# Large loads of one transformer-style layer cut into pieces and issued in another order

## The edit

All x tiles of a block are loaded by `load_x`, two blocks ahead of use, apart from `prep_vec`. In the attention stage the bias table and the mask are issued first, then the context part of keys and values, then keys, queries and values in four pieces each, and each matmul waits for its own piece. In the first MLP pass the six pieces of `w_up` are issued pair by pair with a semaphore for each pair, and each matmul waits for its own pair.

```diff
+        def load_x(bi):
+            j, nt, isctx = blocks[bi]
+            for i in range(nt):
+                t = j * 4 + i
+                xt, xdeps, xs = xring.get()
+                tk_ld = P.dma("sync", xt, tile_src(t), s_x[xs], deps=xdeps)
+                x_of[t] = (xt, xs, tk_ld)
+
         def prep_vec(bi):
             j, nt, isctx = blocks[bi]
             for i in range(nt):
                 t = j * 4 + i
-                xt, xdeps, xs = xring.get()
-                tk_ld = P.dma("sync", xt, tile_src(t), s_x[xs], deps=xdeps)
+                xt, xs, tk_ld = x_of.pop(t)
...
+        load_x(0)
+        load_x(1)
         prep_vec(0)
         prep_pe(0)
         for bi in range(nb):
+            if bi + 2 < nb:
+                load_x(bi + 2)
             if bi + 1 < nb:
                 prep_vec(bi + 1)
             fm(bi)
...
-        tk_k = P.dma("sync", kna_sb[:, :, :], kna_d[:, :, :].rearrange("c p n -> p c n"))
-        P.dma("sync", vna_sb[:, 0:17, :], vsrc[:, 0:17, :], "ld_c")
-        tk_v = P.dma("sync", vna_sb[:, 17:34, :], vsrc[:, 17:34, :], "ld_c")
-        tk_q = P.dma("sync", qna_sb[:, :, :], qna_d[:, :, :].rearrange("c p n -> p c n"))
         tk_b = P.dma("sync", btab[:, :, :, :].rearrange("p e h q -> p (e h q)"), rpbg_d[:, :])
         tk_m = P.dma("sync", mneg[:, :, :].rearrange("p e q -> p (e q)"), cst2_d[:, o2:o2 + n2])
+        tk_kp[4] = P.dma("sync", kna_sb[:, :, N:NT], ksrc[:, :, N:NT])
+        tk_vp[4] = P.dma("sync", vna_sb[:, 32:34, :], vsrc[:, 32:34, :])
+        for pc in range(4):
+            tk_kp[pc] = P.dma("sync", kna_sb[:, :, pc * 1024:(pc + 1) * 1024], ksrc[:, :, pc * 1024:(pc + 1) * 1024])
+            tk_qp[pc] = P.dma("sync", qna_sb[:, :, pc * 1024:(pc + 1) * 1024], qsrc[:, :, pc * 1024:(pc + 1) * 1024])
+            tk_vp[pc] = P.dma("sync", vna_sb[:, pc * 8:(pc + 1) * 8, :], vsrc[:, pc * 8:(pc + 1) * 8, :])
...
-                          deps=[tk_k, tk_q] + pdeps, inc=(hh == 3))
+                          deps=[tk_kp[kt // 8], tk_qp[qt // 8]] + pdeps, inc=(hh == 3))
...
-                          deps=[tk_e, tk_v] + odeps, inc=(hh == 3))
+                          deps=[tk_e, tk_vp[kt // 8]] + odeps, inc=(hh == 3))
...
-                for part in range(2):
-                    c0 = part * DFF + pas_ * 11 * 128
-                    for cb in range(0, 11 * 128, 512):
-                        w_ = min(512, 11 * 128 - cb)
+                for pi, cb in enumerate(range(0, 11 * 128, 512)):
+                    w_ = min(512, 11 * 128 - cb)
+                    for part in range(2):
+                        c0 = part * DFF + pas_ * 11 * 128
                         tk_ = P.dma("gpsimd", dst[:, :, part * 1408 + cb:part * 1408 + cb + w_],
-                                    w_up_d[:, c0 + cb:c0 + cb + w_].rearrange("(k p) n -> p k n", p=128), s_w4[pas_])
+                                    w_up_d[:, c0 + cb:c0 + cb + w_].rearrange("(k p) n -> p k n", p=128), sems[pi])
...
-                                      hb[:, k, :], start=(k == 0), stop=(k == 7), deps=[tk1, tk_w4] + pd, inc=(k == 7))
+                                      hb[:, k, :], start=(k == 0), stop=(k == 7), deps=[tk1, tk_w4p[fp // 4]] + pd, inc=(k == 7))
```

More of the change, by code:

```diff
@@ L495, in tile_src @@
             return ctx_d[(t - 32) * 128:(t - 31) * 128, :]
-        def prep_vec(bi):
+        x_of = {}
+        def load_x(bi):
             j, nt, isctx = blocks[bi]
@@ L502, in prep_vec @@
                 tk_ld = P.dma("sync", xt, tile_src(t), s_x[xs], deps=xdeps)
+                x_of[t] = (xt, xs, tk_ld)
+        def prep_vec(bi):
+            j, nt, isctx = blocks[bi]
+            for i in range(nt):
+                t = j * 4 + i
+                xt, xs, tk_ld = x_of.pop(t)
                 tk_ss = P.act(junk[:, :], xt, AF.Square, accum_out=ssA[:, t:t + 1], deps=[tk_ld])
@@ L688, in build @@
         onaT_all = es.enter_context(nc.sbuf_tensor("t_onaT", [128, 2, 512], BF16))
-        tk_k = P.dma("sync", kna_sb[:, :, :], kna_d[:, :, :].rearrange("c p n -> p c n"))
         vsrc = vna_d[:, :].rearrange("(t p) e -> p t e", p=128)
-        P.dma("sync", vna_sb[:, 0:17, :], vsrc[:, 0:17, :], "ld_c")
-        tk_v = P.dma("sync", vna_sb[:, 17:34, :], vsrc[:, 17:34, :], "ld_c")
-        tk_q = P.dma("sync", qna_sb[:, :, :], qna_d[:, :, :].rearrange("c p n -> p c n"))
+        ksrc = kna_d[:, :, :].rearrange("c p n -> p c n")
+        qsrc = qna_d[:, :, :].rearrange("c p n -> p c n")
         tk_b = P.dma("sync", btab[:, :, :, :].rearrange("p e h q -> p (e h q)"), rpbg_d[:, :])
@@ L696, in build @@
         tk_m = P.dma("sync", mneg[:, :, :].rearrange("p e q -> p (e q)"), cst2_d[:, o2:o2 + n2])
+        tk_kp, tk_vp, tk_qp = {}, {}, {}
+        tk_kp[4] = P.dma("sync", kna_sb[:, :, N:NT], ksrc[:, :, N:NT])
[4 more added lines that the diff above has]
+            tk_vp[pc] = P.dma("sync", vna_sb[:, pc * 8:(pc + 1) * 8, :], vsrc[:, pc * 8:(pc + 1) * 8, :])
         tk_bt = None
@@ L1275, in build, with load_wu @@
                 junk4 = T_("junk4", [128, 1024], BF16)
-            def load_wu(dst, pas_):
-                tk_ = None
-                for part in range(2):
-                    c0 = part * DFF + pas_ * 11 * 128
-                    for cb in range(0, 11 * 128, 512):
-                        w_ = min(512, 11 * 128 - cb)
+            def load_wu(dst, pas_, sems):
+                toks_ = []
+                for pi, cb in enumerate(range(0, 11 * 128, 512)):
+                    w_ = min(512, 11 * 128 - cb)
+                    tk_ = None
+                    for part in range(2):
+                        c0 = part * DFF + pas_ * 11 * 128
                         tk_ = P.dma("gpsimd", dst[:, :, part * 1408 + cb:part * 1408 + cb + w_],
-                                    w_up_d[:, c0 + cb:c0 + cb + w_].rearrange("(k p) n -> p k n", p=128), s_w4[pas_])
-                return tk_
+                                    w_up_d[:, c0 + cb:c0 + cb + w_].rearrange("(k p) n -> p k n", p=128), sems[pi])
+                    toks_.append(tk_)
+                return toks_
             if pas == 0:
-                s_w4 = [P.newsem(), P.newsem()]
-                tk_w4 = load_wu(wu, 0)
-                tk_w4n = load_wu(wu_n, 1)
+                s_w4a = [P.newsem(), P.newsem(), P.newsem()]
+                s_w4b = P.newsem()
+                tk_w4p = load_wu(wu, 0, s_w4a)
+                tk_w4 = tk_w4p[-1]
+                tk_w4n = load_wu(wu_n, 1, [s_w4b] * 3)[-1]
                 for cb in range(2):
                     tk_w4n = P.dma("gpsimd", wd_n[:, :, cb * 512:(cb + 1) * 512],
-                                   w_down_d[:, cb * 512:(cb + 1) * 512].rearrange("(k p) n -> p k n", p=128), s_w4[1])
+                                   w_down_d[:, cb * 512:(cb + 1) * 512].rearrange("(k p) n -> p k n", p=128), s_w4b)
             else:
                 tk_w4 = tk_w4n
+                tk_w4p = [tk_w4n] * 3
             h2bring = Ring([h2b_all[:, i, :].rearrange("p (k n) -> p k n", k=8) for i in range(2)])
```

## The program it belongs to

```python
# per sample: x (4096, 1024), ctx (256, 1024); D_FF = 2816
hx = modulate(rmsnorm(x, norm1_g), sh1, sc1)           # hc the same for ctx
(xq, xk, xv, xrq, xrk, xrv, xrg, xga, xgb) = split(hx @ w_in)
o_na  = neighbourhood_attention(xq, xk, xv, ck, cv, rpb)   # 8 heads of 64, window 8 x 16, plus all context keys
o_ret = bi_retention(rope2d(xrq), rope2d(xrk), xrv, ...)   # 4 heads, chunks of 128, both directions
x = x + g1 * (sigmoid(xga) * (o_na @ w_proj_na) + sigmoid(xgb) * (o_ret @ w_proj_ret)) @ w_out
hx2 = modulate(rmsnorm(x, norm2_g), sh2, sc2)
u = depthwise_conv3(hx2 @ w_up) + conv_b               # 5632 columns
a, val = split(u, 2)
x = x + g2 * (silu(a) * val) @ w_down
return rmsnorm(x, final_norm_g)
```

## The kernel as it stood

| | before |
|---|---|
| time, 2 runs | 3805.98 and 3906.82 us, median 3856.4 us |
| profiled execution, its own time | 3812.53 us |
| its span, slowest of 8 cores | 3811.0 us (3773.0 to 3811.0 us) |
| TensorE (PE) busy | 2839.2 us, 74% of the span |
| VectorE (DVE) busy | 1686.5 us, 44% |
| ScalarE (ACT) busy | 1267.8 us, 33% |
| GpSimd (POOL) busy | 947.4 us, 25% |

### Its profile

The page is one execution under the profiler, slowest core; times in us unless marked ns, Lnnn a source line. Parts: engine busy times, 40 slices in busy tenths (PEclk is TensorE's granted clock), DMA queues, the critical chain, the costliest instruction groups (busy, mean ns, idle before and its releaser), DMA issues.

```text
span 3811.0 us, 61736 instructions; the slowest of 8 cores (3773.0 to 3811.0 us)
## 1 busy us (share of the span) xinstructions
PE 2839.2 (74%) x19592; PEld 1837.0 (48%) x19592; DVE 1686.5 (44%) x4180; ACT 1267.8 (33%) x2373; POOL 947.4 (25%) x1135
## 2 busy tenths in 40 slices
PE   6857677780677775256649898883489989999998
PEld 5723233330444553133427676762366655555554
DVE  0033233330444444456642333332478876655564
ACT  0032322220445554232322222221356654433442
POOL 0001111111000001256642333232233323333333
PEclk9678888895555555569989999997799999999999
DMA  9433322227000003956552989876952222222221
GB/s 219 150 110 97 99 86 95 90 83 221 8 8 10 10 8 56 228 159 144 147 117 93 100 109 100 108 101 45 158 97 54 54 76 75 72 71 77 82 90 56
DMA packets 448670, 358.41 MB, mean 94 GB/s; under 512 B 197472, under 2 KB 392288, under 8 KB 446816
## 3 DMA queue, kind: packets, MB, share of 16 engines
q1 hardware_dynamic: 411472, 318.29, 36.2%
q0 software_dynamic: 36880, 36.18, 6.7%
HBM read 272.28 MB, written 118.30 MB: 102 GB/s over the span
## 4 chain that ended last, share of the span: by engine, by line
PE 49%; DVE 19%; DMA 11%; issue 10%; POOL 5%; ACT 4%; SPq 2%; DVEq 1%; ACTq 0%; POOLq 0%
PE psum_all L134 44%; DVE t_ct L158 8%; PE psum_all L758 4%; DMA t_wa<-w_ada 2%; DVE t_rtmp L150 2%; DVE t_T L150 2%; ACT t_junk L147 2%; SPq L86 2%; POOL t_x L150 2%; DMA hx2T<-t_h 1%; DVE t_S L158 1%; DMA t_wu<-w_up 1%; DVE t_on L155 1%; DMA t_V<-vr 1%; ACT t_PT L147 1%
## 5 line engine op out<-in xcount | busy, mean ns | idle before, releaser
L158 DVE SCALAR_TENSOR_TENSOR t_ct<-psum_all,sb_cst,t_ct 128x256 f32<-128x256 f32 x1408 | 649.2, 481 | 191.5 <-ACT t_ct L147 89.4
L134 PE MATMUL psum_all<-t_h2b,t_wu 128*128 128x258 bf16 x2816 | 356.6, 274 | 107.2 <-DMA t_wu<-w_up 78.1
L147 ACT ACTIVATE t_ct<-psum_all,sb_cst 128x256 f32<-128x256 f32 x704 | 355.8, 555 | 122.3 <-PE psum_all L134 109.2
L150 POOL TENSOR_TENSOR t_hT<-t_ct 128x256 bf16<-128x256 f32 x352 | 256.2, 728 | 555.4 <-DVE t_ct L158 468.4
L134 PE MATMUL psum_all<-t_h2b,t4n_wu 128*128 128x258 bf16 x2816 | 350.0, 274 | 51.0 <-DVE t_ct L158 25.0
L134 PEld LDWEIGHTS psum_all<-t_h2b,t_wu 128*128 128x128 bf16 x2816 | 254.5, 98 | 209.3 <-issue 176.4
L134 PEld LDWEIGHTS psum_all<-t_h2b,t4n_wu 128*128 128x128 bf16 x2816 | 260.3, 98 | 141.3 <-issue 103.2
L134 PE MATMUL psum_all<-t_hxb,t_wg 128*128 128x256 bf16 x2048 | 260.8, 283 | 72.3 <-ACT t_sg L147 50.6
L134 PE MATMUL psum_all<-t_qna,t_kna 64*128 64x128 bf16 x1760 | 266.0, 305 | 63.5 <-DMA t_qna<-qna 63.5
L134 PE MATMUL psum_all<-t_w,t_hx 128*128 128x512 bf16 x1360 | 307.8, 387 | 0.0
L150 DVE TENSOR_TENSOR t_T<-psum_all,t_btab 128x256 f32<-128x256 f32 x624 | 229.3, 418 | 157.9 <-POOL t_btab L150 94.1
(11 more groups left out here) (110 smaller groups left out, 3780.4 us busy)
## 6 DMA issues: line engine op xcount, KB each, us to landing
t_xt<-x SPq DMA_DIRECT2D x64, 512.0 KB, 6.9
t_wa<-w_ada SPq DMA_DIRECT2D x12, 2048.0 KB, 11.6
t_V<-vr SPq DMA_DIRECT2D x67, 256.0 KB, 5.3
t_h2b<-hx2T SPq DMA_DIRECT2D x32, 516.0 KB, 6.3
x<-t_x SPq DMA_DIRECT2D x32, 512.0 KB, 6.9
t_x1b<-x SPq DMA_DIRECT2D x32, 512.0 KB, 6.9
y<-t_x SPq DMA_DIRECT2D x32, 512.0 KB, 3.0
t_oTb<-oT SPq DMA_DIRECT2D x16, 768.0 KB, 18.0
```

What stands on the lines that cost most here:

```text
L134: return self.op("tensor", lambda e: e.matmul(out, lhsT, rhs, start=start, stop=stop), deps, inc)
L147: return self.op("scalar", lambda e: e.activation(out, in_, func, **kw), deps)
L150: return self.op(eng, lambda e: e.tensor_tensor(out, in0, in1, op), deps)
L158: return self.op("vector", lambda e: e.scalar_tensor_tensor(out, in0, scalar, in1, op0, op1), deps)
```

## On the chip

The edit saved 3.2% of the run time.

| | before | after |
|---|---|---|
| median | 3817.54 us, 10 runs | 3751.32 us, 13 runs |
| lowest | 3805.98 us | 3691.41 us |
| profiled execution, its own time | 3812.53 us | 3697.69 us |
| its span, slowest core | 3811.0 us | 3696.2 us |
| ratio after to before, 95% interval | | 0.9682, 0.9664 to 0.9700 |

The kernel is 3.2% faster. (The median of after also holds executions in which the cores of one die ran at a lower granted clock; the ratio leaves such runs out on both sides.) On the 3812 us of before, the ratio is a gain of 121 us, 114 to 128 by its interval; the two profiled executions differ by 114.8 us.

The account below looks back on a forecast made before the run. Loads that end last in three places leave TensorE idle, all on the path: 45 + 47 + 20 = 112 us off 3812 us gives about 3700 us, 8 times in 10 between 3660 and 3770 us.

Parts of the forecast that it names:

- Projection, 45 us forecast: Projection block starts: ScalarE's waits for x tiles go with loads two blocks ahead, worth 36 to 54 us, taken as 45.
- Attention start, 47 us forecast: Attention start: with table and mask first, the adding ends at about 912 us instead of 959 us, worth about 47 us.
- MLP start, 20 us forecast: MLP start: only the first w_up pair is needed, so matmuls start 30 instead of 49 us after issue, saving about 20 us.
- Later pairs land while earlier ones are used: First MLP pass: later w_up pairs arrive during use of earlier ones; part of the term of about 20 us.
- a way to stay within 2%: Attention and MLP starts: evenly shared DMA engines land first pieces late, both terms shrink, about 3765 us; within 2% had 0.17.
- The way to a slower kernel: Projection: clock falls from 0.8 to 0.5, matmuls cost over 200 us more, some 3900 us; slower had 0.02.

## Afterwards

### Why the prediction was right

It forecast 3700 us, a gain of 112 us in three terms. The profiled execution took 3697.69 us, and the ratio 0.9682 on 3812 us is a gain of 121 us (114 to 128). The three places and what was waited for there were right. That the sum came so close is partly luck: the three terms were 10 us too small together, and a loss of 12 us was left out.

The main cause: at the starts of the projection's blocks and of the attention stage, TensorE stood idle for loads that could have been in flight earlier or in another order (in the projection by way of ScalarE, whose copies it needs). With them moved, projection took 631.2 us in place of 680.2, and attention's start 40.8 us in place of 91.1, in the mean of the cores. That is 99 of the 109 us by which the mean span fell. TensorE's busy time did not change (2835.1 against 2839.2 us).

**Projection, 45 us forecast, 49.0 measured.** The step said that ScalarE's waits for x tiles would vanish, worth 36 us by the chain of waits and at most 54 us by ScalarE's own waits. TensorE's wait for ScalarE's copies of the query results fell from 120.1 to 70.2 us. With the x loads alone in the kernel the stage took 631.9 us, the same as in the full change. The waits of the engine that holds up TensorE were the better measure; the chain counts only the transfer and leaves out the path to its issue, which went too (in the block at 378 us ScalarE waited 5.65 us for a transfer of 4.47 us).

**Attention start, 47 us forecast, 50.3 measured.** The step said that with table and mask first, GpSimd's additions would end 47 us after the first issue, and that the first pieces of keys and queries would land meanwhile. The additions ended after 41.2 us, since the mask landed 21.7 us after its issue and not after 30. The pieces landed only just behind that, with the first score matmul at 42.6 us. The two halves of this part need each other: with table and mask first and the other loads whole the start took 72.6 us, and with everything else in pieces but table and mask last 93.5 us, against 91.1 us before. With whole loads the score matmuls waited for the last of the queries; with the mask last the table wasn't ready. The prediction treated the landing of the pieces as given, which hid that 31.5 of the 50 us depend on it. How much of these is the cutting, and how much that queries no longer stand behind the values, no run separates.

**MLP start, 20 us forecast, 22.3 measured, and half given back.** This is the step that failed. "Later pairs land while earlier ones are used" was not true of the second pair, before which TensorE stood for 3.2 us on the slowest core after its first 64 matmuls. And the sum looked at weights only. The input blocks come on another queue, and the weights of the second pass are still being loaded when the first ones are needed: an input block's transfer took up to 28.9 us, where its median was 6.0 us. It took up to 28.0 us in the kernel before as well, but a first pass that starts 22 us earlier meets more of this traffic: the DMA engines were busy for about its first 105 us on the slowest core, and for about 80 us before. The pass took 413.9 us in place of 402.2 us. With this part alone it took 411.9 us, and its waits for input blocks were 19.6 us in place of 11.5 us before, in the mean of the cores; when the second pass's weights were then issued one after each of blocks 3 to 10, it took 393.7 us and these waits were gone. So of 22 us some 10 are left. The Trainium skill says in "DMA: Bandwidth & Descriptors", section "Issuing engines are not separate DMA queues", that transfers started by sync, scalar and gpsimd run on the same 16 DMA engines and interleave. By that rule a small load on SyncE's queue is slowed by large ones on GpSimd's, and the traces agree: on core 3 the longest transfer of an input block took 28.0 us with the MLP part alone, as in the kernel before, and 15.1 us with the second pass's weights delayed.

**The rivals.** The forecast named a way to stay within 2%: that outstanding transfers share the DMA engines evenly, so that first pieces land late. In attention it did not happen to the table, which landed 18.0 us after issue when it went first, and 30.1 us behind keys, values and queries. It happened in part to the queries: a piece of 1 MB, issued 4.6 us after the table, took some 38 us. In the MLP it happened to the input blocks, but not to the first pair of weights, which was in use 26.3 us after the first issue. The way to a slower kernel was a fall of the projection's clock to 0.5. Its mean granted clock went from 0.86 to 0.89 instead, and the matmuls' busy time stayed (478.4 and 479.1 us).

**What stays open.** The second MLP pass took 2.4 us more, and it did not with the MLP part alone (696.8 against 696.6 us). Some of it goes with the pieces of the attention stage: with them in, whether table and mask came first or last, the second pass took 698.1 and 697.9 us and the first 403.5 and 404.1 us (402.2 before); with table and mask first and no pieces they took 696.6 and 402.2 us. No trace says why. Retention and merge differ by up to 34 us between cores of one execution, so that the 4 us gained there, and a few us of every comparison of whole spans, are not to be explained.

### What to carry to other kernels

Where several loads open a stage, list for the first instruction of each engine what it needs, and issue in that order: here splitting helped only once what stood last in the old order was moved too, and reordering gave its full worth only once what was then waited for was small. Size a load's wait by the wait of the engine that bounds the stage (here TensorE behind ScalarE), not by the transfer in the chain. An earlier start is kept only if everything else that the stage reads early is there as well: look for background loads that run at that time, and issue them where nothing waits beside them.

### What the runs showed of the hardware

SyncE was held for 14.76 us by the issue of 1 MB of queries in 2 KB rows, with 6.4 MB issued in the 4.6 us before it, and for 0.33 us by the issue of the 4.35 MB table at the head of the stage. The same table took 6.46 us to issue behind all the pieces. What stands behind a long issue starts late: with table and mask first and the other loads whole, the issue of the values held SyncE for 42.76 us, and the queries behind them went out 45.8 us after the first load.

The granted clock was 0.50 all through attention, before (962 to 1500 us) as after (864 to 1400 us). That is the lower level, 1.2 GHz. In the stretch of waiting ahead, 864 to 962 us before, it was 0.52, and halving that stretch left the clock of the stage behind it as it was. TensorE is busy there for 407 of 538 us, 406 of 536 after.

The Trainium skill says in "Perfetto Trace Analysis", section "DMA Optimizations", that splitting transfers may allow "some to start sooner". The traces agree for what needs the pieces: with the pieces in, and table and mask last, the first score matmul came 19.9 us after the first issue in the mean of the cores, where it was 58.7 us before. The stage's first addition on VectorE came 2.3 us later all the same, since table and mask stood last.

In retention and merge four cores of an execution are quicker than the other four, by 19 us in the mean before (cores 0, 2, 5 and 6) and by 14 us after (cores 0, 2, 5 and 7). Which cores they are changes between executions, but in all eight profiled executions the quick four are one of each of the pairs 0 and 1, 2 and 3, 4 and 5, 6 and 7. No run here shows why.
